# Norm rows and row copies spread by TensorE instead of DMA, the first norm in one operation per half, and ScalarE taking one tile's statistics, in a hybrid decoder layer on 8 cores

## The chip, the cores and the metric

One Trainium2 chip, all 8 cores, one launch. Every core runs the same program on its own 64 tokens (and on all tokens before them, which the recurrence needs). The time is device microseconds of the slowest core.

## The reference, cut to what matters

```python
h = layer_norm(concat([meta, x]), ln_in_g, ln_in_b)            # 16 + 512 tokens, D = 1024
proj = h @ w_in                                                # xr, gate_r, xp, gate logits
y_a = rglru_branch(xr, gate_r, ...) @ w_proj_a                 # conv, two block gates, scan
y_b = pool_branch(xp, pool_w, pool_scale) @ w_proj_b           # trailing means over 2, 4, 8, 16
merged = sigmoid(g0) * y_a + sigmoid(g1) * y_b
h = layer_norm(ALPHA * h + merged @ w_out, ln1_g, ln1_b)       # the first norm below
ids, wts = peer_retrieve(h, w_q, sub_keys)   # 8 heads: top 16 of 128 twice, top 16 of 256 sums
u, v = expert_u[ids], expert_v[ids]          # 128 experts for each token
ffn = sum_e wts_e * gelu(u_e . h) * v_e
h = layer_norm(ALPHA * h + ffn, ln2_g, ln2_b)                  # the second norm below
```

All of it is float32. A core gathers 128 experts for each of 64 tokens; a row of the table `uv_d` is one expert's u and v, 8 KB.

## The kernel before

The front normalises five tiles of tokens (`row_stats`, `row_norm`, `row_transposes`, `transposed`): the core's own 64 tokens (`OWN_TILE`, tile 0), then four tiles of up to 128. VectorE takes mean and variance of each, ScalarE the square root, VectorE the normalised rows, and TensorE transposes them. The transposed rows and the recurrence's weights are split into a high and a low part (`rows_high`, `rows_low`, `weight_high`, `weight_low`), since the recurrence's products are made of three matmuls (`three`); `x_unit(0, 0)` is the first of them. Up to about 118 us TensorE works through these products with hardly a gap.

From there a core has 64 tokens in two halves of partitions: partition p and p + 64 belong to one token, and hold the two halves of its 1024 columns. `halves` makes each product in two calls, one for each half. The output product accumulates in bank `O_BANK`. The first norm (`half_norm(0, ...)`) reads it: statistics of each half, a small matmul with `pair` that averages the two halves, variance and mean, ScalarE's square root, then (x - mean) * weight, and last times 1/deviation plus bias in two pieces, which give `h1`. TensorE transposes `h1` (`square_transposes`) to `h1t`, ScalarE and VectorE take it out of PSUM, and then come the query products for three groups of heads, `PIECES` (rounds 0, 1, and 2 with 3): eight products with the tiles `q0`, `q1`, `q2` of the weight ring, transposes of q, and scores (`S_BANK`). `keep_warm` is a number of transposes whose result nobody reads.

Weights come by the queue of SyncE (`stream`) into a ring of 16 tiles of 512 KB; a tile is asked for when the product 16 tiles before it has used its place, and the last eight tiles of the queries follow the eight tiles `ya`. GpSimd has a queue of its own, in this order: the eight tiles of `wo`, `lnh` (weight and bias of both norms, one row for each half, copied to 64 partitions each), `keys`, then `h1dup` (the full row of `h1`, copied to both halves of the partitions; four transfers), and then the gathers.

The experts are a loop of 64 slots (`SLOTS`), each one gather of 128 rows, 1.05 MB, into one of 8 buffers (`BUFS`). In slot j `hidden(j)` on VectorE multiplies u with `h1dup` and sums, ScalarE takes the gelu, `diagonal(j)` makes a diagonal matrix, and TensorE adds diagonal x v to `F_BANK`. GpSimd gathers for slot j when TensorE has done slot j - 8 (`v_used`). The last slot comes in two halves, u first. The indices of a round of 16 slots come from `retrieve`, on VectorE: the first needs the scores of `q0` only, and the later three stand in the loop ahead of slots 6, 22 and 38. The softmax weights of round 0 wait for an exponential on ScalarE (`weights_exp(0)`, L878), which stands in ScalarE's order behind the work on all three query pieces. The loop starts with it. The second norm (`half_norm(1, ...)`) is the end.

## Time and profile before

| | |
|---|---|
| median of 3 runs | 377.05 us (376.05 to 377.17) |
| profiled execution, its own time | 377.56 us |
| span of its slowest core (7) | 375.8 us |
| spans of the other seven | 366.7 to 370.4 us |
| TensorE / VectorE / ScalarE / GpSimd busy on core 7 | 71% / 65% / 30% / 23% |
| moved by DMA on core 7 | 112.75 MB, 300 GB/s over the span |

The span runs from the first to the last instruction of a core; the execution's own time is 1.8 us longer. The page of the profile shows the slowest core, core 7. One thing must be kept in mind in reading it: core 7 is 5.4 us longer than the next core, so its page tells of things that the other seven don't have.

### The profile page before, as it was taken

How to read it: one execution, taken by the hardware profiler on the slowest of the kernel's cores; microseconds unless marked ns; L12 is line 12 of the kernel's file. 1: busy time of each engine (PE TensorE's matmuls, PEld its weight loads, DVE VectorE, ACT ScalarE, POOL GpSimd, SP SyncE). 2: the span in 40 equal slices, each digit the busy share in tenths (PEclk: the TensorE clock that was granted, in tenths of full speed). 3: DMA queues.
4: the chain of work that ended last, by engine and by line, in shares of the span. 5: the costliest groups of instructions: out<-in, count | busy, mean ns of one | idle time of the engine just before them, and what ended most of it. 6: DMA issues, size and time to landing. Idle time of an engine off the chain costs nothing.

```text
span 375.8 us, 4062 instructions; the slowest of 8 cores (366.7 to 375.8 us)
## 1 busy us (share of the span) xinstructions
PE 268.0 (71%) x1387; PEld 138.7 (37%) x1387; DVE 242.8 (65%) x605; ACT 112.8 (30%) x243; POOL 85.8 (23%) x84
## 2 busy tenths in 40 slices
PE   3789999999999998844835466445666176666872
PEld 3467898995985446401301000011000010010330
DVE  4989989474999913810699644796447975444464
ACT  2829448459689311100412000121002100000001
POOL 0000000000041002430062734317444064443200
PEclk9889999999999999975585955558555585555598
DMA  7999999927999999999679999999999999999971
GB/s 199 325 329 319 321 330 334 312 110 228 271 268 309 228 241 359 355 317 344 217 222 304 331 334 344 337 344 344 337 342 341 319 337 343 330 352 339 329 329 28
DMA packets 22453, 112.75 MB, mean 300 GB/s; under 512 B 2960, under 2 KB 3216, under 8 KB 14112
## 3 DMA queue, kind: packets, MB, share of 16 engines
q0 software_dynamic: 11008, 73.93, 59.3%
q1 hardware_dynamic: 11136, 38.45, 32.5%
q8 instruction: 11, 0.18, 0.2%
q10 hardware_dynamic: 288, 0.11, 0.1%
q14 instruction: 10, 0.08, 0.1%
HBM read 111.70 MB, written 0.26 MB: 298 GB/s over the span
## 4 chain that ended last, share of the span: by engine, by line
DMA 41%; PE 31%; DVE 14%; issue 6%; SPq 4%; ACT 3%; DVEq 0%; ACTq 0%
DMA uv<-uv_d,idx 28%; PE ps L415 10%; DMA ring<-wq_d 9%; PE ps L408 6%; PE ps L410 6%; PE ps L409 6%; DMA ring<-wgr_d 4%; SPq L340 3%; DVE junk L1250 2%; DVE M L1053 1%; PE ps L540 1%; DVE diag L1257 1%; DVE X L1051 1%; ACT M L765 1%; DVE eq L1159 1%
## 5 line engine op out<-in xcount | busy, mean ns | idle before, releaser
L415 PE MATMUL ps<-uv,diag 128*64 128x512 f32 x256 | 101.6, 906 | 77.2 <-DVE diag L1257 77.1
L1250 DVE CUSTOM_DVE_ANT_0 junk<-h1dup,uv 128x1024 f32<-128x1024 f32 x64 | 78.4, 1225 | 63.2 <-DMA uv<-uv_d,idx 62.6
L392 POOL DMA_INDIRECT uv<-uv_d,idx x63 | 75.0, 1191 | 125.7 <-PE ps L415 112.1
L415 PEld LDWEIGHTS ps<-uv,diag 128*64 128x64 f32 x256 | 18.1, 182 | 157.3 <-DVE diag L1257 153.9
L885 ACT ACTIVATE gz<-z 128x1 f32<-128x1 f32 x64 | 13.0, 203 | 145.0 <-DVE z L1250 145.0
L408 PE MATMUL ps<-ht_hi,whi 128*128 128x256 f32 (+1 forms) x128 | 37.8, 295 | 0.0
L410 PE MATMUL ps<-ht_hi,wlo 128*128 128x256 f32 (+1 forms) x128 | 37.1, 290 | 0.0
L409 PE MATMUL ps<-ht_lo,whi 128*128 128x256 f32 (+1 forms) x128 | 37.0, 289 | 0.0
L369 POOL DMA_DIRECT2D wo<-wo_d x8 | 4.4, 581 | 102.6 <-PE ps L410 102.6
L408 PEld LDWEIGHTS ps<-ht_hi,whi 128*128 128x128 f32 x128 | 24.8, 194 | 3.3 <-issue 2.4
L415 PE MATMUL ps<-ring,ht 128*64 128x512 f32 x96 | 23.4, 617 | 2.6 <-DMA ring<-wgr_d 2.6
L623 PE MATMUL ps<-ring,h1t 128*64 128x256 f32 (+1 forms) x96 | 17.9, 514 | 10.2 <-DMA ring<-wq_d 5.8
L409 PEld LDWEIGHTS ps<-ht_lo,whi 128*128 128x128 f32 x128 | 24.8, 194 | 0.0
L410 PEld LDWEIGHTS ps<-ht_hi,wlo 128*128 128x128 f32 x128 | 24.8, 194 | 0.0
L1257 DVE TENSOR_SCALAR diag<-sel,gz,wts 128x64 f32<-128x64 f32 x64 | 19.9, 310 | 0.3 <-ACT gz L885 0.3
L1017 DVE SCALAR_TENSOR_TENSOR X<-xrp,par,X 128x528 f32<-128x528 f32 x24 | 18.5, 769 | 0.8
L408 PE MATMUL ps<-xc_hi,whi 128*128 128x256 f32 (+1 forms) x64 | 18.5, 289 | 0.5 <-ACT RT L750 0.5
L410 PE MATMUL ps<-xc_hi,wlo 128*128 128x256 f32 (+1 forms) x64 | 18.2, 284 | 0.0
L409 PE MATMUL ps<-xc_lo,whi 128*128 128x256 f32 (+1 forms) x64 | 18.2, 284 | 0.0
L461 PE MATMUL ps<-ident 128*128 128x128 f32 x83 | 13.5, 320 | 3.0 <-DMA ident<-ident_d 3.0
L916 DVE TENSOR_TENSOR wlo<-ring,whi 128x1024 fp32r<-128x1024 f32 x12 | 14.6, 1219 | 0.8 <-ACT whi L680 0.8
L461 PEld LDWEIGHTS ps<-ident 128*128 128x128 f32 x83 | 11.3, 166 | 8.9 <-issue 5.9
(178 smaller groups left out, 361.6 us busy)
## 6 DMA issues: line engine op xcount, KB each, us to landing
ring<-wgl_d SPq DMA_DIRECT2D x16, 512.0 KB, 18.0
ring<-wq_d SPq DMA_DIRECT2D x16, 512.0 KB, 23.7
ring<-wrnn_d SPq DMA_DIRECT2D x12, 512.0 KB, 16.1
ring<-wgr_d SPq DMA_DIRECT2D x8, 512.0 KB, 17.7
ring<-wpa_d SPq DMA_DIRECT2D x8, 512.0 KB, 7.7
wo<-wo_d POOLq DMA_DIRECT2D x8, 512.0 KB, 10.4
ring<-wxp_d SPq DMA_DIRECT2D x4, 512.0 KB
ring<-wpb_d SPq DMA_DIRECT2D x4, 512.0 KB, 4.3
```

The lines of the kernel that those rows point to most:

```text
L392: G.indirect_dma_start(uv[:, j % BUFS, :], None, uv_d, bass.IndirectOffsetOnAxis(ap=idx[:, j:j + 1], axis=0))\
L408: mm(out, lhi, rhi, start=start, stop=False)
L409: mm(out, lhi, rlo, start=False, stop=False)
L410: return mm(out, llo, rhi, start=False, stop=stop)
L415: last = mm(ps[half * OWN:(half + 1) * OWN, bank, :], stationary, tile[:, half * HD:(half + 1) * HD], start=start, stop=stop)
L461: nc.tensor.transpose(ps[:, bank, 0:P], ident[:, :], ident[:, :])
L623: last = mm(ps[half * OWN:(half + 1) * OWN, Q_BANK[n], 0:width], h1_rows(k), ring[:, ring_slot(name), col:col + width], start=k == 0, stop ...
L885: S_.activation(gz[:, j:j + 1], z[:, j:j + 1], ACT.Gelu_apprx_tanh).then_inc(gz_ready, 1)
L916: V.tensor_tensor(wlo[:, m % 2, :], ring[:, ring_slot(("rnn", m)), :], whi[:, m % 2, :].bitcast(F32), ALU.subtract).then_inc(rnn_split, 1)
L1017: ins = V.scalar_tensor_tensor(y, x[:, k:k + SEQ], w[k], y, ALU.mult, ALU.add)
L1250: V.tensor_tensor_reduce(junk[:, :], h1dup[:, :], uv[:, j % BUFS, 0:D], 1.0, 0.0, ALU.mult, ALU.add, z[:, j:j + 1]).then_inc(z_ready, 1)
L1257: V.tensor_scalar(diag[:, j % 2, :], sel2[:, :], gz[:, j:j + 1], wts[:, j:j + 1], ALU.mult, ALU.mult)\
```

## The change

- GpSimd no longer copies the norms' weight and bias to 64 partitions each: it brings one row for each half (`ln_rows`, 8 KB each), and TensorE spreads them when they are needed, by a matmul with a column of ones (`norm_rows`).
- `h1dup` is no longer made by four transfers but by two matmuls with `pair` behind the scores of `q0`, and two copies of ScalarE times 2.
- The first norm makes (x - mean) / deviation in one operation for each half (`xn`). `xn` is transposed, and weight and bias are applied as it is taken out of PSUM, as columns (`ln1_cols`, one small transpose and one copy made earlier), in eight pieces of 64 columns. The query products wait for these pieces one by one. `h1` itself is made afterwards.
- The output product takes its rows in another order and waits for ScalarE's half of the merged rows first, for VectorE's only at the fifth.
- In both norms EPS is added by ScalarE's bias and not by an operation, and VectorE reads the averages out of PSUM.
- In the front ScalarE takes tile 1's mean and deviation by two passes (`row_spread`), and VectorE's order changes.
- In `retrieve` the sums of pairs and the maximum over them stand behind the first index.
- The loop's products go to two banks of 256 columns each, with four calls for a slot. The last two slots come in halves: both u, then both v. The second norm's statistics are taken a bank at a time, and its last step is one operation of 512 columns.
- `WARM` has 1 and 4 transposes around the first norm, not 8, 16 and 3.

```diff
-WARM = (16, 8, 16, 3, 8)
+WARM = (16, 1, 4, 8)
+OUT_ORDER = (0, 1, 4, 5, 2, 3, 6, 7)
...
-                G.dma_start(lnh[half * OWN:(half + 1) * OWN, :, :, :].rearrange("p n k d -> p (n k d)"),
-                            ln_d[half:half + 1, :].partition_broadcast(OWN)).then_inc(lnh_in, 16)
+                G.dma_start(ln_rows[half * OWN:half * OWN + 1, :, :, :].rearrange("p n k d -> p (n k d)"),
+                            ln_d[half:half + 1, :]).then_inc(ln_in, 16)
...
-            pool.wait_ge(h1_ready, 2)
-            for copy in range(2):
-                for half in range(2):
-                    G.dma_start(h1dup[copy * OWN:(copy + 1) * OWN, half * HD:(half + 1) * HD],
-                                h1[half * OWN:(half + 1) * OWN, :]).then_inc(h1dup_in, 16)
...
-            for k in range(C):
-                last = halves(O_BANK, merged_rows(k), wo[:, k, :], False, k == C - 1)
+            for k in OUT_ORDER:
+                if k == 2:
+                    pe.wait_ge(mgt_dve, 1)
+                last = halves(O_BANK, merged_rows(k), wo[:, k, :], False, k == OUT_ORDER[-1])
...
+            def norm_rows(n, i):
+
+                for half in range(2):
+                    at = half * OWN
+                    last = mm(ps[at:at + OWN, LN_BANK[n][i], :], ones[at:at + 1, :], ln_rows[at:at + 1, n, i, :],
+                              start=True, stop=True)
+                last.then_inc(spread, 1)
...
-                halves(F_BANK, diag[:, j % 2, :], uv[:, j % BUFS, D:2 * D], False, j == SLOTS - 1).then_inc(v_used, 1)
+                for part, bank in enumerate(F_BANK):
+                    for half in range(2):
+                        at = D + half * HD + part * QUARTERS
+                        last = mm(ps[half * OWN:(half + 1) * OWN, bank, 0:QUARTERS], diag[:, j % 2, :],
+                                  uv[:, j % BUFS, at:at + QUARTERS], start=False, stop=j == SLOTS - 1)
...
+            for half in range(2):
+                cols = slice(half * QUARTERS, (half + 1) * QUARTERS)
+                V.tensor_scalar(xn[:, cols], ps[:, O_BANK, cols], nstat[:, 0, 2:3], nstat[:, 0, 8:9],
+                                ALU.subtract, ALU.mult).then_inc(xn_ready, 1)
...
-                if j < SLOTS - 1:
+                if j < SLOTS - SPLIT_SLOTS:
```

GpSimd's whole order after its constants, before:

```order
L369 DMA wo<-wo_d 128x1024 x8
L373 DMA lnh<-ln_d 64x2048 x2
L376 DMA keys<-keys_d 128x2048
L381 DMA h1dup<-h_64 64x512 x4
L392 DMA uv<-uv_d,idx 128x2048 x63
L399 DMA uv<-uv_d,last_idx 128x1024 x2
```

and now:

```order
L392 DMA wo<-wo_d 128x1024 x8
L396 DMA ln_rows<-ln_d 1x16x128 x2
L399 DMA keys<-keys_d 128x2048
L409 DMA uv<-uv_d,idx 128x2048 x62
L416 DMA uv<-uv_d,last_idx 128x1024 x4
```

The four copies of `h1` are gone from between `keys` and the gathers, and two transfers of 64 rows have become two of one row.

TensorE from the output product (`wo`) to the second query piece, before (`L461` is `keep_warm`, `ring,h1t` a query product):

```order
L415 MATMUL ps<-wo,gr 64x512 x16
L461 MATMUL ps<-ident 128x128 x8
L606 MATMUL ps<-nstat,pair 128x2
L461 MATMUL ps<-ident 128x128 x16
L455 MATMUL ps<-ident,h_64 128x128 x4
L461 MATMUL ps<-ident 128x128 x3
L623 MATMUL ps<-ring,h1t 64x256 x16
L455 MATMUL ps<-ident,q 128x128 x2
L637 MATMUL ps<-keys,qt 64x128 x4
L623 MATMUL ps<-ring,h1t 64x256 x16
```

and now (`L478` is `keep_warm`, `L628` is `norm_rows`, `L679` makes `h1dup`):

```order
L432 MATMUL ps<-wo,gr 64x512 x16
L628 MATMUL ps<-ln_rows,ones 64x512 x2
L478 MATMUL ps<-ident 128x128
L638 MATMUL ps<-nstat,pair 128x2
L628 MATMUL ps<-ln_rows,ones 64x512 x2
L478 MATMUL ps<-ident 128x128 x4
L472 MATMUL ps<-ident,xn 128x128 x4
L656 MATMUL ps<-ring,h1t 64x256 x16
L472 MATMUL ps<-ident,q 128x128 x2
L672 MATMUL ps<-keys,qt 64x128 x4
L679 MATMUL ps<-h_99,pair 128x512 x2
L656 MATMUL ps<-ring,h1t 64x256 x16
```

The spreading matmuls stand where idle transposes stood, and the two for `h1dup` stand behind the first scores, ahead of the second query piece.

VectorE's first rows, before (`htown` is tile 0, the first `htok` with statistics tile 1, the second tile 2; `L932` takes transposes out of PSUM, `L924` makes the low part):

```order
L900 BN_STATS stats<-htown 64x6 x2
L902 BN_AGGR mv<-stats 64x2
L904 TENSOR_SCALAR veps<-mv 64x1
L900 BN_STATS stats<-htok 128x6 x2
L902 BN_AGGR mv<-stats 128x2
L904 TENSOR_SCALAR veps<-mv 128x1
L909 RECIPROCAL rstd<-sdev 64x1
L911 TENSOR_SCALAR htown<-htown,mv,rstd 64x1024
L909 RECIPROCAL rstd<-sdev 128x1
L911 TENSOR_SCALAR htok<-htok,mv,rstd 128x1024
L932 TENSOR_SCALAR ht_66<-ps,par 128x64 x4
```

and now:

```order
L976 BN_STATS stats<-htown 64x6 x2
L978 BN_AGGR mv<-stats 64x2
L983 RECIPROCAL rstd<-sdev 64x1
L990 TENSOR_SCALAR htown<-htown,mv,rstd 64x1024
L1011 TENSOR_SCALAR ht_70<-ps,par 128x64 x4
L983 RECIPROCAL rstd<-sdev 128x1
L987 TENSOR_SCALAR htok<-htok,nmean,rstd 128x1024
L976 BN_STATS stats<-htok 128x6 x2
L978 BN_AGGR mv<-stats 128x2
L1011 TENSOR_SCALAR h_97<-ps,par 128x128 x4
```

Tile 1's statistics have left VectorE, and tile 0 is taken out of PSUM before tile 1 is normalised.

## Rows read from the trace of the kernel before

**Rows 1.** Spans and granted clock of the cores.

```profile
core 4: 370.4 us, clock 0.783
core 7: 375.8 us, clock 0.773
```

**Rows 2.** DMA issues: kind, count, KB each, us to landing.

```profile
lnh<-ln_d POOLq DMA_DIRECT2D x2, 512.0 KB, 18.4
h1dup<-h POOLq DMA_DIRECT2D x4, 128.0 KB
```

**Rows 3.** Windows of core 7: busy of five engines, clock, DMA share, GB/s.

```profile
124.00:140.00 16.00, 15.34 (x79) 6.98 (x77) 7.71 (x13) 2.99 (x5) 0.00 (x0) 1.00 1.02 215
...
184.00:192.00 8.00, 6.29 (x20) 1.44 (x20) 7.90 (x25) 2.30 (x6) 3.74 (x3) 0.75 0.32 91
...
240.00:280.00 40.00, 20.98 (x54) 3.71 (x52) 26.18 (x76) 4.14 (x15) 15.76 (x13) 0.59 0.99 341
```

**Rows 4.** The same windows of core 4.

```profile
124.00:140.00 16.00, 15.33 (x84) 7.33 (x82) 8.34 (x15) 3.67 (x5) 0.00 (x0) 1.00 1.02 287
...
184.00:192.00 8.00, 0.60 (x4) 0.00 (x0) 7.45 (x39) 1.94 (x3) 2.85 (x4) 0.81 0.94 303
```

**Rows 5.** Timeline of core 7, 165 to 188 us.

```profile
170.52 1.98 PE L623 MATMUL ps<-ring,h1t 128*64 128x512 f32 x4 [2.87 <-DMA ring<-wq_d]
...
175.41 1.98 PE L623 MATMUL ps<-ring,h1t 128*64 128x512 f32 x4 [2.92 <-DMA ring<-wq_d]
...
181.79 2.08 PE L641 MATMUL ps<-h,alpha_ident 128*128 128x512 f32 x2
...
182.06 1.22 DVE L1250 CUSTOM_DVE_ANT_0 junk<-h1dup,uv 128x1024 f32<-128x1024 f32 x1
...
187.72 1.89 POOL L392 DMA_INDIRECT uv<-uv_d,idx  x1 [23.86 <-PE ps L415]
```

**Rows 6.** Timeline of core 3: first gather, last statistics.

```profile
155.94 1.00 POOL L392 DMA_INDIRECT uv<-uv_d,idx  x1 [6.63 <-DVE idx L1209]
...
362.16 0.70 DVE L1119 BATCH_NORM_STATS2 stats<-ps 128x6 f32<-128x512 f32 x1 [1.18 <-PE ps L415]
```

**Rows 7.** Timeline of core 4: first gather, last statistics.

```profile
154.39 1.00 POOL L392 DMA_INDIRECT uv<-uv_d,idx  x1 [6.63 <-DVE idx L1209]
...
363.39 0.70 DVE L1119 BATCH_NORM_STATS2 stats<-ps 128x6 f32<-128x512 f32 x1 [1.18 <-PE ps L415]
```

**Rows 8.** Timeline of core 3, the front.

```profile
15.69 1.04 ACT L680 ACTIVATE whi<-ring 128x1024 fp32r<-128x1024 f32 x1
...
23.00 0.39 PE L408 MATMUL ps<-ht_hi,whi 128*128 128x256 f32 x1 [1.80 <-DVE ht_lo L924]
```

**Rows 9.** Timeline of core 7, output product to first index.

```profile
132.84 0.38 ACT L859 ACTIVATE gr<-ps 128x256 f32<-128x256 f32 x1 [7.51 <-PE ps L585]
...
133.82 7.09 PE L415 MATMUL ps<-wo,gr 128*64 128x512 f32 x32 [0.56 <-DVE gr L1114]
...
143.84 0.88 DVE L1139 SCALAR_TENSOR_TENSOR h<-h,nstat,lnh 128x256 f32<-128x256 f32 x2
...
145.25 0.42 DVE L1145 COPY h1t<-ps 128x256 f32<-128x256 f32 x1 [0.53 <-PE ps L455]
...
145.77 3.67 PE L623 MATMUL ps<-ring,h1t 128*64 128x256 f32 x32 [0.24 <-issue]
...
153.28 0.16 DVE L1209 SCALAR_TENSOR_TENSOR idx<-sif 128x1 uint32<-128x1 f32 x1
```

**Rows 10.** Timeline of core 7, the end.

```profile
367.22 0.31 DVE L1257 TENSOR_SCALAR diag<-sel,gz,wts 128x64 f32<-128x64 f32 x1 [0.27 <-ACT gz L885]
...
368.72 0.70 DVE L1119 BATCH_NORM_STATS2 stats<-ps 128x6 f32<-128x512 f32 x1 [1.18 <-PE ps L415]
...
372.46 1.13 SPq L359 DMA_DIRECT2D out_d<-final  x2
```

**Rows 11.** Weight loads of core 7, 200 to 350 us, by line.

```profile
L415 PEld LDWEIGHTS ps<-uv,diag 128*64 128x64 f32 x204 | 14.8, 188 | 142.1 <-DVE diag L1257 139.8 <-issue 2.2
```

More of the change, by code:

```diff
@@ L155, in layer @@
     nstat = place("nstat", [P, 2, 10], F32)
-    h1 = place("h1", [P, HD], F32)
+    ln1_rows = place("ln1_rows", [P, P], F32)
+    ln1_cols = place("ln1_cols", [P, 2, 2, HD // P], F32)
+    ones = place("ones", [P, OWN], F32)
+    eps = place("eps", [P, 1], F32)
     htown = place("htown", [P, D], F32)
@@ L217, in layer @@
     r = [region]
+    h1 = place("h1", [P, HD], F32, r)
     h1dup = place("h1dup", [P, D], F32, r)
@@ L223, in layer @@
     final = place("final", [P, HD], F32, r)
+    xn = place("xn", [P, HD], F32, r)
+    gain = xn
     S2 = place("S2", [P, 2, KEYS], F32, r)
@@ L245, in layer @@
     r = [max(r[0], r_after_wo[0])]
-    lnh = place("lnh", [P, 2, 2, HD], F32, r)
+    ln_rows = place("ln_rows", [P, 2, 2, HD], F32, r)
     keys = place("keys", [P, 2, D], F32, r)
@@ L639, in _ @@
                 last.then_inc(s_ready, 1)
-            mm(ps[:, F_BANK, :], alpha_ident[:, :], h1[:, :], start=True, stop=False)
+                if n == 0:
+                    pe.wait_ge(h1_ready, 1)
+                    for half in range(2):
+                        own = slice(half * OWN, (half + 1) * OWN)
+                        mm(ps[:, DUP_BANK[half], :], pair[own, :], h1[own, :], start=True, stop=True).then_inc(h1dup_done, 1)
+            for part, bank in enumerate(F_BANK):
+                mm(ps[:, bank, 0:QUARTERS], alpha_ident[:, :], h1[:, part * QUARTERS:(part + 1) * QUARTERS],
+                   start=True, stop=False)
+            norm_rows(1, 0)
+            norm_rows(1, 1)
             for j in range(SLOTS):
                 pe.wait_ge(diag_ready, j + 1)
-                if j == SLOTS - 1:
-                    pe.wait_ge(last_v_in, 16)
-                halves(F_BANK, diag[:, j % 2, :], uv[:, j % BUFS, D:2 * D], False, j == SLOTS - 1).then_inc(v_used, 1)
+                if j >= SLOTS - SPLIT_SLOTS:
+                    pe.wait_ge(last_v_in[j - SLOTS + SPLIT_SLOTS], 16)
+                for part, bank in enumerate(F_BANK):
+                    for half in range(2):
+                        at = D + half * HD + part * QUARTERS
+                        last = mm(ps[half * OWN:(half + 1) * OWN, bank, 0:QUARTERS], diag[:, j % 2, :],
+                                  uv[:, j % BUFS, at:at + QUARTERS], start=False, stop=j == SLOTS - 1)
+                    if part == 0 and j == SLOTS - 1:
+                        last.then_inc(first_done, 1)
+                last.then_inc(v_used, 1)
                 if SLOTS - 9 < j < SLOTS - 3:
-                    keep_warm(WARM[4], X_BANK[0])
+                    keep_warm(WARM[3], WARM_BANK)
             pe.wait_ge(pst_ready, 2)
@@ L874, in _ @@
                 S_.activation(qt[:, cols], ps[:, QT_BANK[n], 0:width], ACT.Copy).then_inc(qt_ready, 1)
+                if n == 0:
+                    for half in range(2):
+                        act.wait_ge(h1dup_done, half + 1)
+                        S_.activation(h1dup[:, half * HD:(half + 1) * HD], ps[:, DUP_BANK[half], :], ACT.Copy, scale=2.0)\
+                            .then_inc(h1dup_ready, 1)
             def weights_exp(rd):
@@ L891, in _ @@
             ch = Steps(dve, dve_step)
+            V.memset(eps[:, :], EPS)
+            V.memset(ones[:, :], 1.0).then_inc(ones_ready, 1)
             V.memset(lam[:, 11, 0:1], 1.0).then_inc(one_ready, 1)
@@ L901, in row_stats @@
                 ch.wait()
-                ch.done(V.bn_aggr(mv[0:rows, t, :], stats[0:rows, t, :]))
-                ch.wait()
-                V.tensor_scalar(veps[0:rows, t:t + 1], mv[0:rows, t, 1:2], EPS, None, ALU.add).then_inc(var_ready, 1)
+                V.bn_aggr(mv[0:rows, t, :], stats[0:rows, t, :]).then_inc(var_ready, 1)
             def row_norm(t):
@@ L1131, in half_norm @@
-                dve.wait_ge(lnh_in, 32)
-                ch.done(V.scalar_tensor_tensor(row, ps[:, bank, :], st[:, 2:3], lnh[:, n, 0, :],
-                                               ALU.subtract, ALU.mult))
-                dve.wait_ge(nsd_ready, n + 1)
-                ch.done(V.reciprocal(st[:, 8:9], st[:, 7:8]))
-                ch.wait()
-                for half in range(2):
-                    cols = slice(half * QUARTERS, (half + 1) * QUARTERS)
-                    V.scalar_tensor_tensor(row[:, cols], row[:, cols], st[:, 8:9], lnh[:, n, 1, cols],
-                                           ALU.mult, ALU.add).then_inc(ready, 1)
```

173 lines of the change are left out of this document (121 added, 52 removed).

## The prediction

> **What bounds the kernel now.** I read the spans of all cores first. Core 7 ends at 375.8 us and the next, core 4, at 370.4 [rows 1], so the time is made of what all cores share and of 5.4 us that core 7 has alone. In the windows the DMA engines are full from about 118 us on. In the loop core 7 moves 341 GB/s [rows 3], and a gather is 128 rows of 8 KB, 1.05 MB, so a slot takes 1.05 / 0.341 = 3.07 us, and 64 of them 197 us. TensorE is granted 0.59 of its clock there and is busy 21 of 40 us, VectorE 26 of 40 [rows 3]: neither ends the slots. The kernel is a front that TensorE and VectorE set, up to the first gather; then a stretch that bytes set; then a tail.
>
> The stretch from the first gather's issue to the second norm's statistics is 362.16 - 155.94 = 206.2 us on core 3 [rows 6] and 363.39 - 154.39 = 209.0 on core 4 [rows 7]. On core 7 it is 368.72 - 153.71 = 215.0 (153.71 is 0.43 behind the start of the first index) [rows 9, 10]. Core 7's surplus can be seen. From 124 to 140 us its engines are full (share 1.02) but move 215 GB/s, where core 4 moves 287 [rows 3, 4]; both are below the loop's 341. In that window the queues carry the last `wo` tiles, `lnh` and `keys`, beside query tiles. `lnh` is two transfers of 512 KB that take 18.4 us to land [rows 2], and all of it reads two rows of HBM again and again. The shortfall leaves query tiles behind, and behind them they meet the gathers: the last products of core 7 wait for tiles at 170.52 and 175.41, 4.9 us apart [rows 5], where 512 KB alone would take 1.5. The loop begins only behind them (`weights_exp(0)`), at 182.06, and the ninth gather goes out at 187.72 [rows 5]. So from 184 to 192 core 7's engines are 0.32 busy, 5.4 us lost, where core 4's are at 0.94 [rows 3, 4].
>
> **The change, part by part.**
>
> *Bytes.* `lnh` becomes 16 KB and `h1dup` goes: 1.05 + 4 x 0.13 = 1.57 MB less ahead of the gathers [rows 2], at 0.335 MB/us 4.7 us of DMA. If it is `lnh` that holds the rate down, the 16 us at 215 GB/s cost core 7 another 16 x (1 - 215/335) = 5.7 us and core 4 16 x (1 - 287/335) = 2.3, of which a part comes back. Together 5 to 10 us of queue are gone, and at the time of the first gather the query tiles should all be in. What then is left over is no gain: gathers can't begin before their indices. So the bytes are worth only what query tiles still take from the gathers. On core 7 that is the whole surplus over core 3, 8.8 us, and some of the rest; on the other cores I take one us (two thirds of a 512 KB tile at 1.5 us; the bounds are zero and two tiles, 3 us).
>
> *The front.* On core 3 the first split product starts at 23.00, 1.80 us idle, released by VectorE's `ht_lo` [rows 8]. VectorE no longer has tile 1's statistics: two operations of 512 columns at 0.70 [rows 10] and two small ones, about 1.7 us. ScalarE gets two passes of 1024 columns; the nearest row is its copy of 1024 columns, 1.04 us [rows 8], so 2.3 us with the root, and its part of tile 0's transposes comes later. Followed through the new order, the normalised tile 1 comes at about the old time, and `ht_lo` 0.8 to 0.9 us earlier, since it now stands ahead of tile 2's second half. I take 0.85 us on all cores but core 7, with bounds of 0 (the tile of `gr` that lands ahead of it) and 1.8 (the whole wait). The added transpose of weights and its copy lie among some hundred us of matmuls; 0.2 us at most, left at nothing.
>
> *Output product to first index.* The output product can begin with ScalarE's half, ready at 132.84 + 0.38 = 133.22, and not at 133.82 [rows 9]: TensorE is free at 133.3, so 0.5 us. Two EPS operations and a copy go from VectorE's chain: 0.25. `xn` is one operation for each half of 256 columns; the nearest row is the copy of 256 columns out of PSUM, 0.42 [rows 9]. It no longer follows the operation of 512 columns at 0.74, so the first half is ready at about 143.7 where the first half of `h1` was ready at 143.84 + 0.44 = 144.3 [rows 9]: 0.6 in all behind the output product. Then the query product begins when ScalarE has one piece of 64 columns (under the 0.38 that it takes for 256, so 0.3 to 0.38), not when VectorE's copy of 256 ends (145.25 + 0.42) [rows 9]: 0.55. It takes 3.67 us for 16 calls [rows 9], 0.46 for each pair of calls, and the pieces come every 0.3 from two engines, so it doesn't starve. Last, the first index (153.28 [rows 9]) no longer waits for the pair sums and a maximum: 0.3. Sum: 0.5 + 0.6 + 0.55 + 0.3 = 2.0 us. The spreading matmuls are hidden by VectorE's statistics: 16 calls of 512 columns took 7.09 [rows 9], so two take 0.89, in the place of eight transposes.
>
> *Behind the first index.* The other indices of a round come 0.3 us later, under a gather of 3. The two matmuls for `h1dup` delay the second query piece. The nearest row, one call of 512 columns onto 128 rows, took 2.08 at half the clock [rows 5], so two take 1.8 at full clock; less the 2 us won ahead of them this is even. The loop begins near 168 us, the ninth gather goes out at about 174, and eight gathers last until 154 + 25 = 179. That is 5 us of cover. If the loop began 5 us later, the stop would come back.
>
> *The loop.* Four calls of 256 columns in the place of two of 512: the columns are the same and the weight loads double. With 3.07 us a slot and about 2 of TensorE this is covered (see the second rival).
>
> *The tail.* The last diagonal is ready at 367.22 + 0.31, and its v waits there already [rows 10]. Now both u come before both v, 3 us before the end, so the diagonal waits for v: 1.1 us less from the last byte to the last matmul. From statistics to store issue is 372.46 - 368.72 = 3.74 [rows 10]. Statistics of 256 columns rather than 512 win 0.33, the operations of EPS and the copy 0.25, and the end loses 0.1 by one whole operation. So 0.5.
>
> *Sum.* First gather on core 3: 155.94 - 2.0 - 0.85 = 153.1. Stretch 206.2 - 1.0 - 1.1 = 204.1, statistics at 357.2. Core 7 had 375.8 - 368.72 = 7.1 us from there to its end [rows 1, 10], now 6.6: 363.8. For core 4: 154.39 - 2.85 = 151.5, stretch 209.0 - 2.1 = 206.9, 358.4, end 365.0. Core 7: 153.71 - 2.0 = 151.7, and with the stretch of core 3 the end is 362.4. The slowest is core 4 with 365.0. The execution's own time lies 1.8 above the span, 366.8; the profiled one stands 0.5 above the median of the runs, 366.3. The largest stretch holds some noise, which needn't meet the largest delay again, and I take half of core 4's excess over core 3 off: **365.5 us**, 3.1% less.
>
> **The rivals.**
>
> *One core stays behind.* If core 7's 215 GB/s come from eight cores reading keys and queries at once and not from `lnh`, its queue stays the bound: the 4.7 us of bytes and the tail's 1.1 and 0.5 come off, and an earlier first gather brings it nothing: 377.05 - 6.3 = 370.8. For it: core 7's window is slow to its end. Against: even so 1.57 MB is three query tiles, and about three came late.
>
> *TensorE becomes the bound, and it gets slower.* In the loop a slot is 8 loads and 8 matmuls of half the length. If at the low clock the loads don't overlap, a slot is 1.98 us (four matmuls of 512 columns, [rows 5]) and 8 x 0.19 us of loads (the mean of the loop's loads, [rows 11]) = 3.5. From 3.07 us on it decides: 64 x 0.43 = 27 us, 392. Against: the 16 query calls of 256 columns took 3.67 with their loads [rows 9], so at full clock they do overlap. The Trainium skill ("TensorE: Matmul & The Clock Gate", section "Back-to-back issue gap") warns of just this: matmul spacing is set by the weight load as well as by the matmul, and a small column count hides it less. By its figure for a load, 64 columns at 1.2 a ns, eight loads are 0.43 us, and the slot would be 2.4 even without overlap, an estimate from that page; the sum above stays.
>
> *The clock falls around the first norm.* 27 idle transposes become 5. The spreading matmuls fill most of the gap, but if TensorE went to 1.2 GHz, the first query piece would take 3.67 us more and its transposes and scores 0.9: first gather 4.6 us later, 370.
>
> *Nothing measurable.* The cores' finish is set by something I don't see, as the gathers' own rate: within 1.1 us of 377.
>
> **How the numbers follow.** Chances: the forecast 0.67, one core behind 0.15, the clock 0.07, TensorE the bound 0.04, nothing measurable 0.03, and 0.04 for better than 362.5 (all cores like the fastest). The forecast's own range is 363 to 368: the leftover of 0 to 3 us, the front of 0 to 1.8, half of core 4's excess. To hold eight in ten it must take in the first rival and the clock, so 362.5 to 371. A measurement of this kernel tells about 0.3%, 1.1 us, from no change. Faster: 0.67 + 0.15 + 0.07 + 0.04 = 0.93; same 0.03; slower 0.04.
>
> **What would show it.** Cores within some 3 us of each other; the windows from 124 to 140 us near 330 GB/s, and thin ones just before the first gather; that gather near 152 us; no tile wait in the third query piece; no window under 0.9 of DMA share from 156 us to the end; the last matmul right behind the last landing. I am wrong if one core still ends 5 us behind, if the loop's slots on TensorE exceed 3 us, if the clock is 0.5 from 140 to 160, or if the ninth gather goes out later than 178.

## The result, and the profile after

The changed kernel takes 372.44 us (median of 4 runs, 372.11 to 372.66), the kernel before, on the same chip, 376.80 (376.05 to 377.17). The ratio is 0.9884, with a 95% interval from 0.9867 to 0.9901: 1.2% faster, where 3.1% was forecast. 372.44 lies outside the forecast range of 362.5 to 371.0. Times and ratios are of executions in which no die ran slower than the other at a lower granted clock; where the profiled one had such cores (cores 0 and 1 of e2 and e3) only the others are read, and the profile of the kernel before, 377.56 us, is itself counted so for its core 7.

The spans and clocks of the cores after:

```profile
core 0: 370.8 us, clock 0.781
core 1: 366.7 us, clock 0.809
core 2: 370.0 us, clock 0.797
core 3: 370.4 us, clock 0.781
core 4: 365.8 us, clock 0.788
core 5: 368.6 us, clock 0.793
core 6: 369.0 us, clock 0.794
core 7: 364.7 us, clock 0.802
```

Core 7, which ended at 375.8 [rows 1], is now the first to end. The gap that made the slowest core is gone, but the rest didn't move: the mean over the eight spans is 368.25 after and 369.56 before, and without core 7 it is 368.76 after and 368.67 before. The slowest cores are now 0, 3 and 2.

The windows of core 7 after, in the columns of [rows 3]:

```profile
124.00:132.00 8.00, 7.89 (x40) 3.28 (x36) 7.21 (x12) 1.37 (x3) 0.00 (x0) 1.00 0.98 340
132.00:140.00 8.00, 7.97 (x44) 3.32 (x42) 0.55 (x2) 1.67 (x2) 0.00 (x0) 1.00 1.01 332
...
146.00:154.00 8.00, 7.04 (x61) 3.97 (x59) 4.27 (x20) 1.85 (x4) 1.01 (x1) 1.00 0.57 192
...
184.00:192.00 8.00, 3.40 (x16) 1.92 (x18) 7.72 (x23) 2.11 (x5) 1.01 (x1) 0.50 0.98 334
```

The last pair in each row is the share and the rate of the DMA engines. 215 GB/s [rows 3] have become 332 to 340. Just before the first gather the engines are only 0.57 busy: all query tiles are in and the indices are not. And the stop at 184 to 192 us (0.32 and 91 GB/s in [rows 3]) is gone.

What the path gained is read on core 1, and what it lost on core 0. First core 1, from the first norm's statistics to the first gather (start, duration, engine, line, operation, and in brackets the idle time ahead and what ended it):

```profile
140.07 1.07 PE L628 MATMUL ps<-ln_rows,ones 1*64 1x512 f32 x4
140.19 0.70 DVE L1213 BATCH_NORM_STATS2 stats<-ps 128x6 f32<-128x512 f32 x1 [6.70 <-PE ps L432]
...
144.14 3.67 PE L656 MATMUL ps<-ring,h1t 128*64 128x256 f32 x32
...
151.83 1.01 POOL L409 DMA_INDIRECT uv<-uv_d,idx  x1 [32.80 <-DVE idx L1293]
```

The same on core 0:

```profile
140.35 0.70 DVE L1213 BATCH_NORM_STATS2 stats<-ps 128x6 f32<-128x512 f32 x1 [6.70 <-PE ps L432]
...
144.44 4.97 PE L656 MATMUL ps<-ring,h1t 128*64 128x256 f32 x32
...
153.43 1.00 POOL L409 DMA_INDIRECT uv<-uv_d,idx  x1 [34.24 <-DVE idx L1293]
```

From statistics to first gather it is 11.64 us on core 1 and 13.08 on core 0; before it was 12.77 on every core. Core 0's first query product takes 4.97 us and not 3.67: from 143.7 to 147.1 its granted clock is 0.5, which is 1.2 GHz and not 2.4. So it is on cores 0, 2, 5 and 6 (13.08 to 13.33 us); cores 1, 3, 4 and 7 keep the clock and stand at 11.64 or 11.65. The third number from the end of a window is the clock; core 0, and behind it core 1:

```profile
144.00:147.00 3.00, 3.00 (x14) 1.59 (x15) 2.35 (x6) 1.13 (x4) 0.00 (x0) 0.50 1.00 351
```

```profile
144.00:147.00 3.00, 2.96 (x28) 1.92 (x28) 2.38 (x6) 0.97 (x4) 0.00 (x0) 1.00 1.02 330
```

And core 0 just ahead of the fall:

```profile
140.30:143.70 3.40, 3.39 (x18) 1.37 (x17) 2.42 (x8) 0.29 (x1) 0.00 (x0) 1.00 0.98 336
```

TensorE is busy for 3.39 of 3.40 us there (the first pair of numbers), so it isn't idle time that the fall follows. It ran the four spreading calls, each over one row, where idle transposes over 128 rows stood before. (The trace has two records for a call, so the line with `x4` is two of them, and the other two follow 1.5 us later.)

The slowest stretch behind the first gather is core 3's:

```profile
157.55 7.04 PE L656 MATMUL ps<-ring,h1t 128*64 128x512 f32 x32
...
165.87 0.60 ACT L938 ACTIVATE q<-ps 128x512 f32<-128x512 f32 x1 [8.87 <-PE ps L656]
...
179.13 1.89 POOL L409 DMA_INDIRECT uv<-uv_d,idx  x1 [15.52 <-PE ps L693]
...
363.62 0.43 DVE L1366 BATCH_NORM_STATS2 stats<-ps 128x6 f32<-128x256 f32 x1
```

and core 4's, which is one of the fastest:

```profile
156.99 7.04 PE L656 MATMUL ps<-ring,h1t 128*64 128x512 f32 x32
...
164.07 0.60 ACT L938 ACTIVATE q<-ps 128x512 f32<-128x512 f32 x1 [7.62 <-PE ps L656]
...
173.73 1.39 POOL L409 DMA_INDIRECT uv<-uv_d,idx  x1 [10.45 <-PE ps L693]
...
358.91 0.43 DVE L1366 BATCH_NORM_STATS2 stats<-ps 128x6 f32<-128x256 f32 x1
```

ScalarE takes the third query piece out 8.32 us behind the product's start on core 3, and 7.08 on core 4. Core 3's clock then falls from 167.1 to 180.7 us, and its ninth gather goes out at 179.13, not at 173.73. These are two more places where cores part. From the first gather's issue (152.96 on core 3, 152.41 on core 4) to the last statistics it is 210.7 and 206.5 us; before it was 206.2 and 209.0 [rows 6, 7].

There is one more difference, in the loop. Core 0 from 200 to 350 us, before and after:

```profile
200.00:350.00 150.00, 86.92 (x210) 16.56 (x208) 88.65 (x242) 15.30 (x54) 59.33 (x49) 0.57 0.99 338
```

```profile
200.00:350.00 150.00, 83.92 (x400) 35.93 (x399) 87.84 (x238) 15.25 (x54) 60.60 (x50) 0.58 0.99 332
```

In this stretch the eight cores move 336 to 338 GB/s before and 332 to 336 after, with the engines as full (a share of 0.99).

### The profile page after: what moved, and what is told of

It is laid out like the page before. It is cut to its first block, busy times and chain, and to the rows that moved or that the text cites. A ratio compares the mean times of both kernels' runs of the same rounds, so it can differ in the third digit from the quotient of the medians.

```text
span 370.8 us, 4601 instructions; the slowest of 8 cores (364.7 to 370.8 us)
## 1 busy us (share of the span) xinstructions
PE 269.7 (73%) x1644; PEld 164.1 (44%) x1644; DVE 243.5 (66%) x602; ACT 117.8 (32%) x254; POOL 83.1 (22%) x81
## 4 chain that ended last, share of the span: by engine, by line
PE 41%; DMA 31%; DVE 16%; issue 6%; ACT 4%; POOL 1%; SPq 0%; DVEq 0%; ACTq 0%
DMA uv<-uv_d,idx 29%; PE ps L432 7%; PE ps L425 6%; PE ps L693 6%; PE ps L427 6%; PE ps L426 6%; PE ps L656 4%; DMA htok<-xs_d 2%; DVE M L1131 1%; DVE junk L1338 1%; PE ps L461 1%; PE ps L559 1%; PE ps L472 1%; PE ps L672 1%; PE ps L628 1%
## 5 line engine op out<-in xcount | busy, mean ns | idle before, releaser
L693 PE MATMUL ps<-uv,diag 128*64 128x256 f32 x512 | 103.0, 557 | 81.0 <-DVE diag L1345 79.6
L693 PEld LDWEIGHTS ps<-uv,diag 128*64 128x64 f32 x512 | 45.2, 193 | 138.0 <-DVE diag L1345 111.8
L409 POOL DMA_INDIRECT uv<-uv_d,idx x62 | 72.7, 1172 | 146.6 <-PE ps L693 100.8
L425 PE MATMUL ps<-ht_hi,whi 128*128 128x256 f32 (+1 forms) x128 | 37.0, 289 | 1.0 <-DVE ht_lo L1003 1.0
L432 PE MATMUL ps<-ring,ht 128*64 128x512 f32 x96 | 24.5, 641 | 0.1
L656 PE MATMUL ps<-ring,h1t 128*64 128x256 f32 (+1 forms) x96 | 15.7, 484 | 0.0
L478 PE MATMUL ps<-ident 128*128 128x128 f32 x61 | 11.7, 354 | 2.9 <-DMA ident<-ident_d 2.9
L425 PEld LDWEIGHTS ps<-xc_hi,whi 128*128 128x128 f32 x64 | 12.0, 188 | 1.6 <-issue 0.8
```

Source lines behind the costliest of these rows:

```text
L409: G.indirect_dma_start(uv[:, j % BUFS, :], None, uv_d, bass.IndirectOffsetOnAxis(ap=idx[:, j:j + 1], axis=0))\
L425: mm(out, lhi, rhi, start=start, stop=False)
L432: last = mm(ps[half * OWN:(half + 1) * OWN, bank, :], stationary, tile[:, half * HD:(half + 1) * HD], start=start, stop=stop)
L656: last = mm(ps[half * OWN:(half + 1) * OWN, Q_BANK[n], 0:width], h1_rows(k), ring[:, ring_slot(name), col:col + width], start=k == 0, stop ...
L693: last = mm(ps[half * OWN:(half + 1) * OWN, bank, 0:QUARTERS], diag[:, j % 2, :], uv[:, j % BUFS, at:at + QUARTERS], start=False, stop=j = ...
```

## The experiments

The kernels ran on four chips beside the kernel before: e1 to e4 on chip A, e5 to e8 on B, e9 to e12 on C, e13 to e16 on D; the first measurement is of another chip still. "The stretch" below is from the first gather's issue to the last statistics.

**1. Is it the copies of weight and bias that hold the rate down?** Edit of the kernel before (its norms then lack weight and bias):

```diff
-            for half in range(2):
-                G.dma_start(lnh[half * OWN:(half + 1) * OWN, :, :, :].rearrange("p n k d -> p (n k d)"),
-                            ln_d[half:half + 1, :].partition_broadcast(OWN)).then_inc(lnh_in, 16)
+            for k in range(2):
+                G.memset(lnh[:, :, k, :], 1.0 - k).then_inc(lnh_in, 16)
```

> The kernel before, with the copies of the norms' rows left out: GpSimd fills lnh with ones and zeros instead, so both norms lack weight and bias. Only 1.05 MB of DMA and nothing of the order on the path changes. Theory A (the slow 16 us from 124 to 140, and with them the core that ends last, come from these copies): the windows from 124 to 140 us move 300 to 340 GB/s on every core, no core waits for query tiles, the slowest span is 370 to 371 and the time 371 to 373, so nearly the whole gain of the change; the other seven cores stay at 367 to 370. Theory B (the gain is that of the shorter path between output product and first gather): the window stays near 215 to 290, one core still ends late, time 375 to 377.

Core 7 from 124 to 140 us in this kernel:

```profile
124.00:140.00 16.00, 15.32 (x88) 7.66 (x86) 10.47 (x17) 5.95 (x9) 0.00 (x0) 1.00 0.98 330
```

330 GB/s, and 332 to 344 on the others; in the kernel before it is 272 to 316 on the seven cores beside core 7. No core is late (367.8 to 370.4). The rate is shown to come from `lnh`. But the ratio to the kernel before is 1.0049 (0.9981 to 1.0117): this chip's kernel before had no core like core 7, and then nothing is won. With no query tile left over the stretch is 206.7 us on the mean of eight cores; in the kernel before it is 206.7 on the seven cores without core 7.

The other way round, the changed kernel with its rows spread by the transfer again, to 64 partitions:

```diff
-                G.dma_start(ln_rows[half * OWN:half * OWN + 1, :, :, :].rearrange("p n k d -> p (n k d)"),
-                            ln_d[half:half + 1, :]).then_inc(ln_in, 16)
+                G.dma_start(ln_rows[half * OWN:(half + 1) * OWN, :, :, :].rearrange("p n k d -> p (n k d)"),
+                            ln_d[half:half + 1, :].partition_broadcast(OWN)).then_inc(ln_in, 16)
```

> The changed kernel with the rows of the norms copied to 64 partitions each by DMA again (TensorE still spreads them from one). Theory A: the windows from 124 to 140 us fall to 215 to 290 GB/s. h1dup's 0.5 MB are still gone and the engines had some 4 us idle before the first gather, so six or seven cores stay where they are, 365 to 371, and one may end late: 372.4 to 375. Theory B: no change, 372.4 within 0.5, since bytes ahead of the gathers are not on any path.

```profile
124.00:140.00 16.00, 15.86 (x81) 6.49 (x76) 7.65 (x13) 2.92 (x5) 0.00 (x0) 1.00 1.02 301
```

That is core 7; all cores show 289 to 301 GB/s at a share of 1.01 or 1.02, so the price of the copies comes back, and yet of cores 2 to 7 none is late (365.7 to 371.4). The low rate is a cost that is mostly hidden. The one profile in which it cost time is that of the kernel before, where core 7 moved 215; what took that core so much lower than the other seven is not shown.

**2. What makes the clock fall ahead of the first query product?** The changed kernel with the spreading matmuls over 64 rows, the others being zero:

```diff
+            G.memset(ln_rows[:, :, :, :], 0.0).then_inc(zeroed, 1)
+            pool.wait_ge(zeroed, 1)
...
-                    last = mm(ps[at:at + OWN, LN_BANK[n][i], :], ones[at:at + 1, :], ln_rows[at:at + 1, n, i, :],
+                    last = mm(ps[at:at + OWN, LN_BANK[n][i], :], ones[at:at + OWN, :], ln_rows[at:at + OWN, n, i, :],
```

> The changed kernel with the spreading matmuls contracting over 64 rows (63 of zeros, filled by GpSimd) and not over one; all else, the number of matmuls and their columns too, is the same. Theory C (TensorE's clock fell to half on cores 0, 2, 5 and 6 at 144 us because matmuls over one row stand where 8 and 16 full transposes stood): the clock stays at 1.00 from 140 to 160 us on all cores, the first query piece takes 3.67 us everywhere, and the slowest core's first gather goes out 1.2 to 1.6 us earlier; time 371 to 372. Theory D (it is the number of idle transposes, 5 and not 27, that lets the clock fall): the clock falls as often as in the changed kernel, time 372.4 within 0.5.

```profile
141.69 1.07 PE L630 MATMUL ps<-ln_rows,ones 64*64 64x512 f32 x4
...
145.76 3.67 PE L658 MATMUL ps<-ring,h1t 128*64 128x256 f32 x32
...
153.45 1.01 POOL L411 DMA_INDIRECT uv<-uv_d,idx  x1 [30.93 <-DVE idx L1295]
```

Core 3. Two spreading calls take 1.07 us as before, the clock falls on none of cores 2 to 7 between 140 and 150 us, and the first gather stands 11.64 or 11.65 us behind the statistics on all six. With one row it fell on all six of these cores in e2, on the same chip. The number of idle transposes is the same in both, so theory D is out. In the five later profiles with 64 rows on chips B and C the clock fell on none of forty cores, and the distance is 11.64 to 11.66.

**3. Do the loop's shorter calls cost anything?** The changed kernel with the loop in two calls of 512 columns and one bank, and the last statistics in one operation:

```diff
-                for part, bank in enumerate(F_BANK):
-                    for half in range(2):
...
+                halves(F_BANK[0], diag[:, j % 2, :], uv[:, j % BUFS, D:2 * D], False, j == SLOTS - 1).then_inc(v_used, 1)
```

> The changed kernel with the loop's products in two calls of 512 columns to one bank again, and the last statistics in one operation. Theory E (twice the weight loads and calls slow the loop, as the rival had it): slots on TensorE shorter, DMA rate from 200 to 320 us back from 333 to 338 GB/s, the stretch from first gather to last statistics 2 to 3 us shorter, time 370. Theory F (the loop is set by the DMA queue alone): rate unchanged, the tail 0.3 us longer, time 372.4 to 373.

It took 369.29 us in a single run, and the loop (200 to 350 us) moved 336 to 340 GB/s. To tell its share, the changed kernel itself (e5) stood beside the version with both edits (e6) on chip B.

> The changed kernel itself once more, on the chip of the next three, so that they have it beside them. All theories: its gather stretch (first packet to last landing) 203 to 206 us, the clock down for 3.4 us near 144 on about half the cores, 334 GB/s in the loop, slowest span within 1.5 us of 370.8 if the chip is as the first one.

> The changed kernel with the spreading matmuls over 64 rows and the loop in two calls of 512 columns. Theory E (the eight short matmuls of a slot cost DMA rate, 334 and not 338 GB/s): loop rate 338, stretch 202 us, with the clock's 1.5 us in all 3 to 3.5 us under the changed kernel. Theory F (the loop's calls don't matter, and stretches differ by chip and core): only the clock's 1.5 us, loop rate as in the changed kernel on this chip within 1 GB/s.

The changed kernel took 369.55 us (369.12 to 371.54), 0.9932 of the kernel before (0.9901 to 0.9963), with the fall of the clock on cores 0, 1, 2, 4 and 5; the one with both edits 368.43, 0.9881 (0.9848 to 0.9915), with no fall. The loop moves 336 to 339 GB/s in the one and 335 to 338 in the other: the number of calls doesn't matter. So the 332 to 336 of the first chip don't come from the calls alone. Here, where the kernel before has no late core, the change is worth 0.7% and not 1.2%.

**4. Is it the burst of eight gathers that makes the first ones slow?** In the version of e6, GpSimd waits for the landing of the gather three before (e7):

```diff
                 if j >= BUFS:
                     pool.wait_ge(v_used, j - BUFS + 1)
+                elif j >= 3:
+                    pool.wait_ge(uv_in[j - 3], 16)
```

> As the one before, and GpSimd waits before gathers 3 to 7 until gather j - 3 has landed, so that the first eight are not written out back to back. Theory G (the first 16 us of gathers move 280 to 300 GB/s because GpSimd writes eight lists of descriptors in 10 us beside them): the first 16 us reach 320 or more and the stretch is 1 to 1.5 us shorter. Theory H (the slow first packets are the eight cores' reads of the same time, whatever is queued): rate stays under 300 and the stretch is the same, or up to 1 us longer where the queue runs thin.

No: in the 16 us behind the first packet they still move 290 to 311 GB/s, against 282 to 321 without the spacing. The time is 367.84 us (367.21 to 368.43), ratio 0.9878 (0.9845 to 0.991), which its runs don't tell from the 368.43 of the version without it. But one thing changed that no theory had. Core 7 of the version without spacing, and behind it core 7 of the spaced one:

```profile
156.10 7.04 PE L658 MATMUL ps<-ring,h1t 128*64 128x512 f32 x32
...
164.47 0.60 ACT L931 ACTIVATE q<-ps 128x512 f32<-128x512 f32 x1 [8.91 <-PE ps L658]
```

```profile
156.49 7.04 PE L660 MATMUL ps<-ring,h1t 128*64 128x512 f32 x32
...
163.57 0.60 ACT L933 ACTIVATE q<-ps 128x512 f32<-128x512 f32 x1 [7.62 <-PE ps L660]
```

The copy stands 8.37 us behind the product's start in the first and 7.08 in the second. Experiment 7 goes into it.

**5. The tail.** The version of e6 with one halved slot, not two (e8):

```diff
-SPLIT_SLOTS = 2
+SPLIT_SLOTS = 1
```

> As e6_both with only the last slot in halves, as in the kernel before. My theory (both u ahead of both v takes the last diagonal off the path): the last statistics come 2.1 to 2.6 us after the last landing and not 1.6, so 0.5 to 1.0 us longer than e6_both. Rival (half gathers of 4 KB rows cost as much rate as the order wins): the same within 0.3 us.

369.19 us (368.46 to 369.67). From the last landing to the last statistics it takes 2.46 us on the mean of the cores, where the changed kernel takes 1.61 beside it. Two halved slots are worth 0.85 us. In time it is 0.76 against the 368.43 of e6.

**6. The front, and the two whole kernels again.** On chip C: the spaced version once more (e9), the same with tile 1's statistics back on VectorE and its old order of the first tiles (e10), the changed kernel (e11), and the kernel before without the copies, its norms again without weight and bias (e12).

> The version of the last but one run again, beside the other three of this call and on their chip. Its ratio was 0.9878 there, where the kernel before had no late core. If the chip has no late core, 0.986 to 0.990; if the kernel before shows one core some 5 us behind the others, 0.975 to 0.980. Theory C (64 rows keep the clock): no fall between 140 and 150 us on any core, 11.65 us from statistics to first gather on each.

> Tile 1's statistics are back on VectorE and its order of the first tiles is that of the kernel before; the rest is the version beside it. Theory A (the front step of the prediction is worth 0.85 us): the first split product starts 0.6 to 1.1 us later than in the version beside it on the mean over the cores, the first norm's statistics as much later, the spans 0.8 us longer. Rival B (the landing of the first tiles and the weights decides it, statistics are covered): the first norm's statistics within 0.3 us of the version beside it.

> The changed kernel once more, on this chip. Theory L (the surplus of one late core is what the change wins in the first measurement over 3 us): 0.9905 to 0.9935 of the kernel before if that has no late core here, 0.983 to 0.990 if it has one. The clock falls at 143 to 146 us on three to five cores, and the first gather of these is 1.3 to 1.7 us later behind the statistics. Rival M (the cores' own spread hides it): a ratio of 0.997 or more.

> The kernel before without the two copies of weight and bias to 64 partitions each (its norms lack weight and bias). Theory L: no gain where the kernel before has no late core (0.998 to 1.003), 1.1 to 1.5 per cent where it has one. Rival N (the rate of 215 to 300 GB/s ahead of the gathers costs every core something): 0.993 to 0.996 also where no core is late.

The front's edit, shortened:

```diff
-            row_spread(SPREAD_TILE)
+            deviation(1)
...
             row_stats(OWN_TILE)
+            row_stats(1)
             row_norm(OWN_TILE)
+            row_norm(1)
```

Core 1's first split product with the old front, and with the new:

```profile
21.71 0.39 PE L429 MATMUL ps<-ht_hi,whi 128*128 128x256 f32 x1 [1.80 <-DVE ht_lo L995]
```

```profile
20.84 0.38 PE L429 MATMUL ps<-ht_hi,whi 128*128 128x256 f32 x1 [0.42 <-DVE ht_lo L998]
```

The first norm's statistics come at 140.70 us with the old front and 140.13 with the new one, means of eight cores: 0.57 us. In time it is 368.75 against 368.09 us, 0.66, which four runs of each don't tell from nothing. The changed kernel stands at 0.9931 of the kernel before (0.9894 to 0.9968), the spaced version with 64 rows and one bank at 0.9884 (0.9846 to 0.9922). The kernel before without the copies stands at 0.9984 (0.9954 to 1.0013): again nothing. But the chip's kernel before had a late core in few runs, so no run sets the copies against a late core, and that they made it rests on core 7's rate and its waits for tiles. Of 19 runs of the kernel before, three had one core at 373.4 to 374.6 us and a time of 375.2 to 376.4; of ten runs of the changed kernel none had a core above 370.2.

**7. The copy behind the third query product, and the ninth gather.** On cores 0, 1 and 3 of the changed kernel in e11 the ninth gather went out at 179.4 to 180.1 us, and in the 8 us behind it the DMA share was 0.93, 0.87 and 0.92. The stretch of these three cores is 209.4 to 210.0 us and that of the other five 205.8 on the mean. On chip D spacing alone (e13), 64 rows alone (e14) and spacing in the kernel before (e15), beside the changed kernel (e16), were to show what makes it late; the edits are those of e7 and e3.

> The changed kernel, where GpSimd waits for the landing of the gather three before it, for gathers 3 to 7. Theory P (eight gathers issued at once delay ScalarE's copy behind the third query product on one die, and with it the loop): the copy starts 7.1 us behind the product's start on all eight cores, the long stretch of low clock from 167 to 181 us is gone, the ninth to tenth gather never stops a DMA window under 0.95 between 176 and 196 us, the largest span is 0.5 to 1 us under that of the changed kernel beside it. The clock still falls at 143 to 146 us on three to five cores. Rival Q (the delay comes from the fall of the clock ahead of the first gather): the copy stays 7.9 to 9.2 us behind on four cores.

> The changed kernel with the spreading matmuls over 64 rows and nothing else. Theory P: four cores of one die still show ScalarE's copy 7.9 to 9.2 us behind the product's start, as the changed kernel does; the clock doesn't fall between 140 and 150 us and the first gather stands 11.65 us behind the statistics on each core, so the ninth gather is before 178 us on all cores. Median 0.5 to 1.2 us under the changed kernel beside it. Rival Q: the copy is at 7.1 us everywhere.

> The kernel before, with the spacing of the first gathers alone. Theory P: the copy behind the third query product at 7.1 us on all cores that don't wait for a query tile; 0 to 1 us less than the kernel before. Rival R (the spacing itself costs a stop of the engines, since only three gathers are in flight): 1 us or more slower.

> The changed kernel as it is, beside the other three on their chip. ScalarE's copy 7.9 to 9.2 us behind the third product's start on the four cores of one die, 7.1 on the others; the clock falls at 143 to 146 us on three to five cores; the slowest core is one with both, or with a ninth gather at 177 us or later. Ratio to the kernel before 0.990 to 0.995 where no core of that is late.

This chip grants TensorE less. Core 0 of e16:

```profile
130.00:144.00 14.00, 14.00 (x61) 5.56 (x59) 3.29 (x8) 1.67 (x2) 0.00 (x0) 0.81 0.99 334
```

The granted clock is 0.81 for 8 to 18 us on end between 113 and 147 us on every core of the four kernels (48 us, from 93, on cores 6 and 7 of e16), a level that no profile of the first chip, B and C shows. The kernel before takes 379.19 us here. From the third product's start to ScalarE's copy, by cores 0 to 7:

| kernel | us |
|---|---|
| changed, first chip | 7.94 8.39 7.90 8.32 7.08 7.08 7.08 7.09 |
| e5, changed | 7.08 7.09 7.08 7.08 7.86 8.29 8.01 8.34 |
| e11, changed | 8.69 9.05 7.87 8.28 7.08 7.09 7.09 7.08 |
| e16, changed | 7.89 8.28 7.93 8.38 7.09 7.69 7.33 7.60 |
| e14, 64 rows | 7.89 8.28 7.98 8.41 7.65 7.13 7.18 7.15 |
| e13, spaced | 7.08 7.08 7.09 7.08 7.09 7.44 7.53 7.14 |
| e15, kernel before, spaced | 7.08 7.12 7.08 7.11 7.08 7.08 7.09 7.18 |

Where eight gathers are issued in one go the copy is 0.8 to 2.0 us late on the four cores of one die, now the one, now the other; spaced it is never late by more than 0.45 (in e7, e9 and e10 it stands at 7.08 or 7.09 on all 24 cores). The cores of chip D that are up to 0.6 us late on the other die had the clock at 0.81 during the product. 64 rows do nothing to the delay. Of theory P the delay holds, and rival Q falls; its gain in time doesn't show. e13 took 377.31 us, 0.9938 (0.9913 to 0.9964), beside the changed kernel's 377.24, 0.9953 (0.9926 to 0.9981), and in the kernel before spacing brings nothing, 1.0014 (0.9983 to 1.0044). 64 rows alone took 375.74 us, 0.9904 (0.987 to 0.9937), which is 1.5 us less than the changed kernel. In e16 the clock is low on core 3 from 171.6 to 185.2 us, and its ninth gather at 183.84 is followed by 8 us at a DMA share of 0.83. But cores 6 and 7 set the time of e16, and neither has that stop, so what curing it is worth can't be read on this chip. In e13 and e14 no core has the clock at 0.5 for more than 7 us on end between 160 and 186, and no share under 0.97 behind the ninth gather: in one profile each, either edit keeps that stop away, and 64 rows win by what they do ahead of the first gather. What in the burst holds the product or the copy back (the weight loads all go out on time) stays open.

## Why the prediction was wrong

The forecast put the gain at 377.05 - 365.5 = 11.5 us, and 4.4 came. The step that failed is the stretch from first gather to last statistics: 204.1 us by the forecast's sum, 208.2 measured. By its own steps, on the eight cores of the first chip:

- **Bytes.** The half on the late core was right: the window from 124 to 140 us went to 332 to 340 GB/s, no query tile is waited for, and core 7 ends at 364.7 us, 2.3 behind the 362.4 given for it. (Its clock is 1.00 from 124 to 140 us in [rows 3], so TensorE's clock didn't make that window slow.) The half on the other cores failed: **"on the other cores I take one us"** is nothing. The stretch without any leftover is 206.7 us (e1) and 207.1 (e12), with it 206.7, each on another chip. Gathers by themselves move only 276 to 327 GB/s in the first 16 us (287 to 324 in e5), so query tiles beside them take little that they could have used. The bound of 0 fits.
- **The front.** 0.85 us forecast, 0.57 measured (e9 against e10, by the start of the first norm's statistics).
- **Output product to first index.** The statistics come at 140.77 us, the mean of eight cores, and 141.99 before: 1.22 us for the front and the output product's 0.5 together, where 1.24 was forecast (core 7 without the front). From there on the forecast had 1.45 (0.6, 0.55 and 0.3): 1.13 came where the clock held (12.77 to 11.64; 0.88 of it up to the query product, 0.25 behind it), and a loss of 0.3 to 0.6 where it fell. The mean first gather is at 153.17 and not at 154.75, 1.6 us earlier and not 2.7.
- **The clock falls around the first norm.** This was a rival with a chance of 0.07, priced at 4.6 us on one assumption, that the whole first piece and its transposes run at 1.2 GHz. It happened on half of the cores, and costs each 1.4 to 1.7 us, as the clock is back after 3.4. The sum should have carried it: "the spreading matmuls fill most of the gap" weighed how long they run and not over how many rows. By runs it is worth 1.5 us (e14 against e16; by the means 1.7, with an interval of 0.5 to 2.8).
- **Behind the first index.** "That is 5 us of cover" failed on some cores. The ninth gather goes out at 173.4 to 179.1 us, where about 174 was forecast and 178 named as the limit. On core 3 nothing of the cover is left: its window from 176 to 184 us moves 304 GB/s at a share of 0.97. The step left out that eight gathers issued together delay the copy behind the third query product, and that the clock then stays low; the two matmuls for `h1dup` were no part of it, at 1.13 us and not the 1.8 given (twice 2.08 at half the clock would have been 2.08).
- **The loop.** That more calls would be covered was right: TensorE is busy 84 of 150 us on core 0, where it was 87, and e5 and e6 don't differ. The rival in which TensorE becomes the bound at 392 us is refuted. But the forecast kept the rate of the loop, and on this chip it went from 336 to 338 GB/s down to 332 to 336. For 64 gathers, 67.1 MB, that is some 1.7 us. In e5 and e11 the same kernel moves 336 to 339, so it isn't the change alone; its cause stays open. The Trainium skill ("TensorE: Matmul & The Clock Gate", section "Back-to-back issue gap") has matmul spacing set by the weight load as well; whatever the loads add here stays under a slot's 3.07 us.
- **The tail.** 1.1 us from the last byte to the statistics was forecast and 0.85 measured. From statistics to the end it is 6.84 and not 7.05, so 0.2 and not 0.5. On core 4 the statistics' operation wins 0.27 and the operations of EPS and the copy 0.24, but (x - mean) x weight now runs in two pieces of 0.88 us together ahead of the reciprocal, which starts 1.22 us behind the variance and not 0.79. That is 0.43 lost; the last operation in one piece wins 0.13, where a loss of 0.1 was forecast.
- **The sum.** "Stretch 206.2 - 1.0 - 1.1 = 204.1" failed by 4.1 us. Its 1.0 was nothing and its 1.1 was 0.85. The stretch of the seven cores other than core 7 was 206.7 on the mean before, so the start of 206.2, core 3's, was 0.5 short. The slower loop added 1.7, and some 0.7 is left for the first gathers and the late ninth one. On the other chips it was 205.9 (e5), 207.2 (e11) and 206.3 (e16), also above 204.1. And half of core 4's excess was to stand for the spread over the cores (half of 1.2 off 366.3 is 365.7, and not quite the 365.5 given). The largest span stood 1.8 (e5), 3.1 (e11) and 2.6 us (first chip) above the mean. Whoever predicts the slowest of eight cores must add this, and not one core's sum.

How much of the 4.4 us is the late core's stays open. Without a late core the change is worth some 2.5 us on chips B and C (0.9932 and 0.9931) and 1.8 on chip D (0.9953). By the two profiles of the first chip it is worth nothing there beside the late core: the slowest of the seven others is at 370.4 us before, and the slowest core after at 370.8. They reach their first gather sooner and lose it again behind it. That the kernel before had a late core in every run of the first chip is inferred from its four times, 376.05 to 377.17, and seen in one profile.

The best version, 64 rows, one bank and spaced gathers, runs at 0.988 of the kernel before on two chips (367.84 and 368.09 us), half a per cent below the changed kernel on each.

## What to carry to other kernels

When a stall on one core is cured, the next slowest core sets the time (370.4 us before and 370.8 after, where the forecast had 365.0), so forecast the mean and the spread over cores apart. Work that replaces idle matmuls must keep the clock as they did, and rows count there: a call over one row took as long as one over 64 and left the clock to fall. A transfer's bytes that are moved out of a full queue are worth only what the work behind them could have used.

## What the runs showed of the hardware

- Matmuls over one row, twice two calls of 512 columns at 1.07 us for two, were followed by a fall to 1.2 GHz on four cores of eight (first chip), three (e4), five (e5) and six (e11). Over 64 rows the same calls took the same 1.07 us and no fall followed.
- Two transfers that spread one row of HBM over 64 partitions pull the core's rate from 330 or more down to 215 to 316 GB/s, with the engines full (a share of 1.02 at 215, 1.00 at 316). The price lies in the packets' time and not in idle engines.
- The first gathers alone move 276 to 327 GB/s for 16 us and 332 to 340 in the loop, spaced or not.
- Beside the gathers the last query tiles of 512 KB came 4.9 us apart [rows 5], where 1.5 us would move one. From 165 to 170 us their queue moved 0.14 MB and the gathers' 1.37 MB on core 7 of the kernel before. The Trainium skill ("DMA: Bandwidth & Descriptors", section "Queues, rings and completion order") has each engine take turns between its queues by the packet. The trace shows the two queues moving side by side, but no run here shows the turns.
- Eight gathers issued within 10 us go with a delay of the hand-over from TensorE to ScalarE that falls some 2 us behind the last issue: 0.7 to 2.2 us on most cores of one die, in each profile of the kernels that issue them so (in the kernel before the waits for tiles hide it on two of the four cores). In the five spaced ones it is 0.45 us at most, with the clock at 0.81.
